# A two-layer hybrid diffusion step on one core: layers written out, norms block by block on two engines, small vectors loaded ahead

### Which function is being tuned?

```python
def _layer(x, cvec, lw, ctx):
    mod = silu(cvec) @ lw["ada_w"] + lw["ada_b"]           # ada_w is 1024 x 6144
    sh1, sc1, g1, sh2, sc2, g2 = split(mod, 6)
    h = rms_norm(x, lw["norm1_g"]) * (1 + sc1) + sh1
    mix, new_ctx = _token_mix(h, lw, ctx)                  # w_in, delta rule, mLSTM, attention, w_out
    x = x + g1 * mix
    h = rms_norm(x, lw["norm2_g"]) * (1 + sc2) + sh2
    return x + g2 * expert_choice_ffn(h, lw), new_ctx      # router, 16 experts of 1024 x 512, top-k tokens each
# after two layers: y = rms_norm(x, final_norm_g) for both groups; the prompt's states are returned too
```

### What does the change do?

1. The loops over layers are Python loops; the `apart` increments are gone.
2. Start-up: SP loads 256 columns of the constants, the vectors, then x. The other 3140 columns are issued behind the first four ada blocks, with a semaphore of their own (`rest_in`), for which GpSimd waits before the delta states and TensorE before the first norm's matmuls. Two more transposes fill banks 0 and 2.
3. The 15 small loads are `load_vectors(l)`: layer 0's at the start, layer 1's after layer 0's router logits.
4. Squares and sums of the first norm run block by block. Layer 0's come right after the transposes of x; those of layer 1 and of the final norm run inside the last combine of the layer before, two blocks behind. A one-column Ln stands ahead of the squares.
5. Products with `rstd` are made per block, and the shift is split: k in 1, 3, 5, 7 (first norm) or 2, 5 (second) on VectorE, the others on ScalarE. The router multiplies k by k, into three banks.
6. Ada rows are copied in one activation over 98 partitions: all four blocks of the first group at once (they share bank 0), and each later block by itself.
7. Tail: one fused VectorE operation for each k.

```diff
+BY_DVE = ((1, 3, 5, 7), (2, 5))
...
-            sp.dma_start(const[:, :], consts).then_inc(start_in, 16)
+            sp.dma_start(const[:, 0:256], consts[:, 0:256]).then_inc(start_in, 16)
...
-            with sp.Fori(0, DEPTH) as l:
+            for l in range(DEPTH):
...
                 i = load_ada(i, 0)
+                if l == 0:
+                    sp.dma_start(const[:, 256:], consts[:, 256:]).then_inc(rest_in, 16)
...
+                if l == 0:
+                    load_vectors(0)
+                    pool.wait_ge(rest_in, 16)
+                else:
+                    pool.wait_ge(T["exc_dve"].sem, T["exc_dve"].before(l))
...
+                if l + 1 < DEPTH:
+                    pool.wait_ge(done["rt_pe"], at("rt_pe", l, "logit"))
+                    load_vectors(l + 1)
...
+            def square_sum(l, w, k, bank):
+                pe.wait_ge(done["nrm_act"], at("nrm_act", l, (f"sq{w}", k)))
+                ins = mm(PS[:, bank, 0:N], ones, norm_sq[:, k, :], start=k == 0, stop=k == KT - 1)
+                if k == KT - 1:
+                    ins.then_inc(T["nrm_pe"].mark(f"ss{w}"), 1)
+
+            def normed(l, w, k):
+                name = "nrm_dve" if k in BY_DVE[w] else "nrm_act"
+                pe.wait_ge(done[name], at(name, l, (f"h{w}", k)))
...
                 for b in range(4):
-                    blk = ada_block(blk, 0, b, b)
+                    blk = ada_block(blk, 0, 0, b)
                 ada_turn(0, 7)
-                pe.wait_ge(done["nrm_act"], at("nrm_act", l, "h0"))
+                if l == 0:
+                    pe.wait_ge(rest_in, 16)
+                for k in range(KT):
+                    normed(l, 0, k)
...
-                pe.sem_inc(apart["pe"], 1)
...
-                for t in range(TILES):
-                    for k in range(KT):
-                        ins = mm(PS[:, 7, 16 * t:16 * t + 16], hT[:, k, 128 * t:128 * t + 128], w_rt[:, k, :],
+                for k in range(KT):
+                    normed(l, 1, k)
+                    for t in range(TILES):
+                        ins = mm(PS[:, 1 + t, 0:NE], hT[:, k, 128 * t:128 * t + 128], w_rt[:, k, :],
                                  start=k == 0, stop=k == KT - 1)
...
-                combine(NE // 2 - 1)
+                for k in range(KT):
+                    combine(NE // 2 - 1, range(k, k + 1))
+                    if k >= 2:
+                        square_sum(l + 1, 0, k - 2, 5)
+                for k in range(KT - 2, KT):
+                    square_sum(l + 1, 0, k, 5)
...
-                for q in range(4):
-                    ins = copy(ada_rows[32 * q:32 * q + 2, 128 * b:128 * b + 128],
-                               PS[32 * q:32 * q + 2, bank, 128 * b:128 * b + 128])
-                ins.then_inc(T["ada_act"].mark(("rows", n, b)), 1)
+                cols = slice(128 * b, 128 * b + 128) if n else slice(0, 512)
+                copy(ada_rows[0:98, cols], PS[0:98, bank, cols]).then_inc(T["ada_act"].mark(("rows", n, b)), 1)
+
+            def squares(l, w, ready):
+                f(idle, K("ones")[:, 0:1], ACT.Ln)
+                for k in range(KT):
+                    ready(k)
+                    f(norm_sq[:, k, :], xT[:, k, :], ACT.Square).then_inc(T["nrm_act"].mark((f"sq{w}", k)), 1)
...
+            def scaled(l, w, k):
+                TT(hT[:, k, :], xT[:, k, :], rstd[:, :], ALU.mult).then_inc(T["nrm_dve"].mark((f"xn{w}", k)), 1)
+
+            def shifted(l, w, k):
+                if k in BY_DVE[w]:
+                    v.drain()
+                    for g, a0, a1 in GROUPS:
+                        n = 2 * (KT * w + k) + g
+                        ins = TS(hT[:, k, a0:a1], hT[:, k, a0:a1], affine[:, n:n + 1], mod[:, 24 * w + k, g:g + 1],
+                                 ALU.mult, ALU.add)
+                    ins.then_inc(T["nrm_dve"].mark((f"h{w}", k)), 1)
...
-            TT(norm_sq, xT, xT, ALU.mult).then_inc(final_dve, 1)
-            v.wait_ge(final_act, 1)
-            TT(hT, xT, over(rstd[:, :], 1, KT), ALU.mult)
-            v.drain()
+            v.wait_ge(done["nrm_act"], at("nrm_act", DEPTH, "sqrt0"))
             for k in range(KT):
-                ins = TS(hT[:, k, :], hT[:, k, :], fin_g[:, k:k + 1], None, ALU.mult)
+                ins = STT(hT[:, k, :], xT[:, k, :], fin_g[:, k:k + 1], rstd[:, :], ALU.mult, ALU.mult)
```

More of the change, by code:

```diff
@@ L236, in build_step @@
         wp = P(2)
+        idle = P(1)
         mx = P(H)
@@ L569, in _ @@
[L569 to L575, removed]
@@ L682, in _ @@
             pe.wait_ge(T["pre_dve"].sem, T["pre_dve"].at(0, "x"))
-            with pe.Fori(0, DEPTH) as l:
+            for l in range(DEPTH):
                 blk = 0
+                if l == 0:
+                    for k in range(KT):
+                        square_sum(0, 0, k, 5)
                 pe.wait_ge(vec_in, 16 * VEC_LOADS + l * (16 * VEC_LOADS))
@@ L1411, in ada_out @@
                     act.wait_ge(done["ada_pe"], at("ada_pe", l, ("tr", n - 1)))
-                for q in range(4):
-                    ins = copy(ada_rows[32 * q:32 * q + 2, 128 * b:128 * b + 128],
-                               PS[32 * q:32 * q + 2, bank, 128 * b:128 * b + 128])
-                ins.then_inc(T["ada_act"].mark(("rows", n, b)), 1)
-            def norm(l, which, sh, a):
-                if which == 0:
-                    act.wait_ge(T["exc_dve"].sem, T["exc_dve"].before(l))
-                    f(norm_sq, xT, ACT.Square).then_inc(T["nrm_act"].mark("sq0"), 1)
-                else:
-                    for k in range(KT):
-                        act.wait_ge(done["mix_dve"], at("mix_dve", l, ("x", k)))
-                        f(norm_sq[:, k, :], xT[:, k, :], ACT.Square).then_inc(T["nrm_act"].mark(("sq1", k)), 1)
-                act.wait_ge(done["nrm_pe"], at("nrm_pe", l, f"ss{which}"))
-                f(rstd[:, :], PS[:, (5, 0)[which], 0:N], ACT.Ln, bias=EPS, scale=1.0 / D)
-                act.drain()
-                f(rstd[:, :], rstd[:, :], ACT.Exp, scale=-0.5).then_inc(T["nrm_act"].mark(f"sqrt{which}"), 1)
-                if which == 0:
-                    for b in range(4):
-                        ada_out(0, b, b)
-                act.wait_ge(done["ada_dve"], at("ada_dve", l, ("mod", which * 2)))
@@ L1451, in _ @@
             act.drain()
-            with act.Fori(0, DEPTH) as l:
+            squares(0, 0, lambda k: None)
+            for l in range(DEPTH):
                 act.wait_ge(done["ada_pe"], at("ada_pe", l, "vec"))
@@ L1694, in _ @@
                         f(sig[:, n % 2, :], PS[:, n % 2, 0:N], ACT.Sigmoid).then_inc(T["mix_act"].mark(("sig", r, c)), 1)
-                norm(l, 1, 24, 1)
+                squares(l, 1, lambda k: act.wait_ge(done["mix_dve"], at("mix_dve", l, ("x", k))))
+                roots(l, 1)
+                shifted(l, 1)
                 act.wait_ge(done["rt_dve"], at("rt_dve", l, "max"))
@@ L1752, in _ @@
             v.drain()
-            with v.Fori(0, DEPTH) as l:
+            for l in range(DEPTH):
                 V.memset(pads, 0.0)
-                norm(l, 0)
+                v.wait_ge(done["nrm_act"], at("nrm_act", l, "sqrt0"))
+                for k in range(KT):
+                    scaled(l, 0, k)
                 def ada_mod(n, bank):
@@ L1777, in _ @@
                 ada_mod(0, 7)
+                for k in range(KT):
+                    shifted(l, 0, k)
                 v.wait_ge(done["gate_pe"], at("gate_pe", l, "proj"))
@@ L2203, in _ @@
                 v.drain()
-                norm(l, 1)
+                v.wait_ge(done["nrm_act"], at("nrm_act", l, "sqrt1"))
+                for k in range(KT):
+                    scaled(l, 1, k)
+                    shifted(l, 1, k)
                 v.wait_ge(done["rt_pe"], at("rt_pe", l, "logit"))
-                lg = PS[:, 7, 0:TILES * NE].rearrange("p (t e) -> p t e", e=NE)
+                lg = PS[:, 1:1 + TILES, 0:NE]
                 RED(smx, lg, AX, ALU.max)
```

113 lines of the change are left out of this document (50 added, 63 removed).

### Where does the old version spend its time?

One profiled execution on the slowest core, in us unless ns is written; L12 is line 12 of the kernel. 1 busy time (PEld: TensorE's weight loads), 2 busy tenths in 40 slices (PEclk: granted clock), 3 DMA queues, 4 the chain that ended last, 5 costly groups with the idle time before them and its releaser, 6 DMA issues.

```text
span 2112.1 us, 30146 instructions
## 1 busy us (share of the span) xinstructions
PE 1865.9 (88%) x11451; PEld 1079.0 (51%) x11451; DVE 726.5 (34%) x1641; ACT 526.3 (25%) x1072; POOL 110.9 (5%) x160
## 2 busy tenths in 40 slices
PE   4988999989999968999778799999999997899995
PEld 2646875455565544333255578645555554533332
DVE  1355431274341132233304554115724211423223
ACT  4253432131350030011043444212214302111101
POOL 2002100001000000000100121000100000000000
PEclk8799999999999969999879899999999999799998
DMA  9222512302214316999842144031041232199990
GB/s 335 104 80 84 180 70 85 80 21 94 76 41 159 119 40 267 428 427 428 328 170 80 41 167 166 20 106 41 26 164 40 80 139 100 40 408 428 427 408 30
DMA packets 95981, 344.69 MB, mean 163 GB/s; under 512 B 21098, under 2 KB 23234, under 8 KB 83424
## 3 DMA queue, kind: packets, MB, share of 16 engines
q1 hardware_dynamic: 92896, 338.36, 41.6%
q0 software_dynamic: 2944, 4.39, 1.0%
HBM read 339.31 MB, written 3.41 MB: 162 GB/s over the span
## 4 chain that ended last, share of the span: by engine, by line
PE 72%; DVE 7%; ACT 7%; issue 5%; DMA 4%; DVEq 2%; PEld 2%; ACTq 1%; PEldq 0%; SPq 0%; POOL 0%; POOLq 0%
PE PS L656 19%; PE PS L1354 10%; PE PS L1378 5%; PE PS L1286 4%; PE PS L663 4%; PE PS L1343 4%; DMA ring<-in_w_expert_up_dram 3%; PE PS L639 3%; PE PS L1064 2%; PE PS L1179 2%; PE PS L1264 2%; PE PS L848 2%; PE PS L862 2%; PE PS L1331 2%; ACT hT L1440 1%
## 5 line engine op out<-in xcount | busy, mean ns | idle before, releaser
L656 PE MATMUL PS<-hT,ring 128*128 128x384 f32 x1600 | 542.2, 495 | 16.3 <-DVE arena L2173 6.0
L656 PEld LDWEIGHTS PS<-hT,ring 128*128 128x128 f32 x1600 | 305.8, 193 | 233.9 <-issue 24.2
L1405 ACT ACTIVATE arena<-PS 128x256 f32<-128x256 f32 (+5 forms) x398 | 168.7, 436 | 560.8 <-PE PS L639 214.8
L1354 PE MATMUL PS<-ring,arena 128*48 128x512 f32 x768 | 225.4, 593 | 1.1 <-DMA ring<-in_w_expert_up_dram 1.1
L1354 PE MATMUL PS<-arena 128*48 128x512 f32 x256 | 112.7, 593 | 3.6 <-DVE arena L2258 2.8
L639 PE MATMUL PS<-const,arena 128*128 128x128 f32 (+2 forms) x551 | 88.4, 290 | 28.9 <-DMA arena<-in_final_norm_g_dram 14.9
L1354 PEld LDWEIGHTS PS<-ring,arena 128*48 128x48 f32 x768 | 65.8, 123 | 77.0 <-issue 77.0
L1343 PE MATMUL PS<-arena 128*128 128x384 f32 x256 | 99.9, 513 | 3.8 <-DVE arena L2281 1.7
L639 PEld LDWEIGHTS PS<-const,arena 128*128 128x128 f32 (+2 forms) x551 | 68.5, 163 | 65.4 <-issue 35.6
L2275 DVE TENSOR_TENSOR arena<-arena,PS 48x512 f32<-48x512 f32 x32 | 22.1, 690 | 224.0 <-ACT arena L1710 224.0
L2267 DVE SCALAR_TENSOR_TENSOR xT<-PS,mod,xT 128x128 f32<-128x128 f32 (+1 forms) x256 | 89.2, 411 | 15.2 <-PE PS L1343 14.3
(11 more groups left out here) (320 smaller groups left out, 2287.0 us busy)
## 6 DMA issues: line engine op xcount, KB each, us to landing
ring<-in_w_expert_up_dram SPq DMA_DIRECT2D x32, 2048.0 KB, 18.4
ring<-in_w_in_dram SPq DMA_DIRECT2D x26, 2048.0 KB, 9.3
ring<-in_ada_w_dram SPq DMA_DIRECT2D x24, 2048.0 KB, 11.1
arena<-in_w_expert_gate_dram SPq DMA_DIRECT2D x16, 2048.0 KB, 13.7
ring<-in_w_expert_down_dram SPq DMA_DIRECT2D x16, 2048.0 KB, 16.3
ring<-in_w_expert_gate_dram SPq DMA_DIRECT2D x16, 2048.0 KB, 14.2
arena<-in_w_expert_down_dram SPq DMA_DIRECT2D x16, 2048.0 KB, 16.8
ring<-in_w_out_dram SPq DMA_DIRECT2D x4, 2048.0 KB, 10.8
```

Source lines behind the costliest of these rows:

```text
L656: ins = mm(out, w[:, k, 128 * c:128 * c + 128], hT[:, k, :], start=k == 0, stop=k == KT - 1)
L1354: ins = mm(PS[64 * n:64 * n + ROWS, u % 2, :], xsT[:, k, u, :], block_view(blk + n)[:, k, :], start=k == 0, stop=k == KT - 1)
L1405: return f(out, in_, ACT.Copy)
```

### How fast was the old version?

| | us |
|---|---|
| median of three runs (lowest, highest) | 2111.95 (2110.11, 2115.28) |
| the profiled execution | 2113.67 |
| its span, first to last instruction | 2112.1 |
| TensorE busy (matmul) | 1865.9, 88% |
| VectorE busy | 726.5, 34% |
| ScalarE busy | 526.3, 25% |
| GpSimd busy | 110.9, 5% |
| granted TensorE clock, mean | 0.952 |

### Did it help?

The edit saved 3.2% of the run time.

The changed kernel took 2044.92 us (median of 4 runs, 2043.12 to 2045.23) where the kernel before took 2112.92 beside it: a ratio of 0.9677, 95% interval 0.9660 to 0.9694. The forecast was 2046.4 with a range of 2032 to 2060. The profiled execution took 2045.23, its span is 2043.2, which is 68.8 under the span before.

The account below looks back on a forecast made before the run. TensorE carries 72% of the chain, DMA 4%, so gains lie where TensorE stands still. Terms 9.7 + 25.5 + 15.6 + 8.3 + 2.5 + 4.0 = 65.6 us off 2113.67, adjusted 1.7 to the median: 2046.4; range 2032 to 2060.

Parts of the forecast that it names:

- Layer start: First layer, start to gate projection: fewer constants ahead of x, one ada copy, split shift; 9.7 us gained, bounds 4.0 to 12.7.
- Layer change: Combine to second layer's gate projection: early vector loads, sums inside the combine; 25.5 us gained, bounds 21 to 27.
- ada 8.35: Step in the layer change: the second layer's first four ada blocks take TensorE 8.35 us.
- Second norm: Norm before the router, both layers: TensorE paces block by block at half clock; 7.8 us each, 15.6 in all.
- the clock stays up: Rival, router and gate projections: shorter pauses leave TensorE at 2.4 GHz; 2028 us, or 2037 if half; chance 0.14.
- Ada copies and loops: Delta steps and layer loops: one ada copy instead of four, 2.5 us; written-out loops, 4 us.
- I cost them at nothing: Router stage: the second layer's vector loads, issued by GpSimd after the logits, were taken to cost 0 us.
- bound of 10.5 us: Router stage: GpSimd's vector-load issues hold up VectorE's top-token picking throughout, 10.5 us lost once, 2057; chance 0.03.
- The start and the layer change keep less: Rival: smaller gains at start, layer change and router, none from registers and copies; 2066 us, half strength 2056; chance 0.15.
- One table: Rival, router norms and tail: one ScalarE table load serves Ln and Exp; 3.8 us more gained, 2042.6; chance 0.03.
- Instruction supply: Rival, both layers: instruction fetch falls behind; 13 stops like the loop jump's eat the gain, 2112 or more; chance 0.03.
- signs that the prediction named as wrong: TensorE waiting for ada or w_in DMA after 45 us, sums awaiting squares singly, VectorE stretched at 763 to 775, longer experts.

Follow-up runs that it names:

- experiment 8: Changed kernel with all 1.7 MB of constants loaded ahead of x, none behind the ada weights; 2049.31 us, ratio 0.9687.
- experiment 5: Changed kernel with the second layer's first w_in loads held until TensorE has used the fourth ada block; 2041.91 us, ratio 0.9658.
- experiment 7: Changed kernel with ScalarE doing all eight scale-and-shift blocks of each norm, none on VectorE; 2052.39 us, ratio 0.9710.
- experiment 9: Changed kernel with router logits tile by tile again, after all eight blocks of the second norm; 2052.76 us, ratio 0.9719.
- experiment 3: Changed kernel with ada blocks of the second and third group copied in four 2-row copies each again; 2048.14 us, ratio 0.9687.
- experiment 1: Kernel before with only its five layer loops written out, extra semaphore increments kept; 2108.91 us, ratio 0.9969.
- experiment 4: Changed kernel with one-column Silu before the experts and Sigmoid before the mLSTM output gates, loading tables early; 2041.59 us, ratio 0.9653.
- experiment 10: Changed kernel with both the early table loads and the held second-layer w_in loads; 2038.10 us, ratio 0.9647.
- experiment 6: Changed kernel with the second layer's fifteen vector loads issued after the experts' last sum; 2056.58 us, ratio 0.9728.
- experiment 2: Kernel before with the layer loops written out and the `apart` increments removed; 2106.48 us, ratio 0.9964.
- experiment 11: Changed kernel with early tables, held w_in loads and the gate projection taken block by block into three PSUM banks; 2032.10 us, ratio 0.9621.

### Why was the prediction right, point by point?

**Layer start: 8.3 for 9.7.** The mechanism was right to a few tenths up to the fourth ada block: transposes at 8.51 (forecast 8.9), fourth block at 36.42 (36), one copy of 0.60, shift 3.61 with VectorE's 2.96 inside. What I missed: TensorE stands 3.0 us ahead of that block, and its 64 matmuls then took 3.24 us at a mean granted clock of 0.56, where the same block takes 1.93 at 1.00 in experiment 8 after a stand of 1.70, and in experiment 5 after one of 3.48:

```profile
38.20 1.93 PE L716 MATMUL PS<-ring,condT 128*2 128x128 f32 x64 [3.48 <-DMA ring<-in_ada_w_dram]
```

So the length of the stand alone does not decide it, and why the clock fell in one trace and not in the other stays open.

**Layer change: 23.0 for 25.5.** The sums ended on time, 11.4 us after the combine's first matmul (forecast 11.2). The undersized step is "ada 8.35": 10.3 us, with 1.82 of stall in it, while w_in's weights were being moved. I had counted its transfers only for the ring, and not as something that runs beside the ada blocks; experiment 5 takes the stall away and finds 8.1. The turn behind it took 1.11 instead of 0.75.

**Second norm: 15.5 for 15.6.** TensorE is the pace at half clock, as experiments 7 and 9 show from both sides; the clock stayed at 0.50 for the 48 records, so the rival "the clock stays up" falls.

**Tail: 9.6 for 8.3.** The fused operations took 0.54 us each, not 0.62, and the transposes behind them 4.69 instead of 5.38. No run takes the tail apart; this is read from the two traces.

**Ada copies and loops: 16.1 for 6.5.** The copies were sized right (2.5 forecast; 2.8 in the two middles at equal clock, experiment 3). The failed step is "I take 4 us; bounds 0 and 12, a fifth of it" for the loops: in the layers' middles alone they are worth 11.3 to 12.8 us. I had taken the share of the sequencers in the chain (DVEq, ACTq) as the measure. No entry of that row would have served: "issue 5%" fell by some 40 us in experiment 1 for 6.6 us of time. What the runs do show is 3.2 us less idle time of TensorE in the first layer's delta steps with the loops alone; which register operations cost it stays open.

**Experts and router: -3.7 for 0.** "I cost them at nothing" failed, but not through the vector loads' bound of 10.5 us. About 2.6 us are the two Silu tables that moved behind a wait (experiment 4), a loss that comes from writing the loops out (experiment 1). The loads cost one operation 0.46 us in the profiled run. In the second layer's router, which has no loads beside it, the broadcast matmuls ran slower (2.07 us at a granted clock of 0.50, against 1.14 before); what set the clock there stays open.

**The port.** The stretched CAST began 0.26 us after GpSimd's issue and ended with it. The Trainium skill (SBUF — State Buffer, section Who interferes with whom) says that between GpSimd and a VectorE instruction in a two-port mode, whichever issues first gets the shared ports for its whole instruction, and names the cast among the operations that can enter such a mode; the trace agrees for this one. It took 0.62 to 0.66 us in seven of the nine traces with these loads in the router stage, 0.26 and 0.17 in the other two (experiments 7 and 10). The searches for the top tokens beside the other fourteen issues took 0.4 us each as before, so my bound of 10.5 us had taken all of VectorE's work for what the section says of some of its operations.

**The rivals.** "The start and the layer change keep less" was right in direction: 3.9 us less there, where its half strength meant 9.6 in all. "One table" falls: the trace still loads Exp's table between Ln and Exp (734.81). "Instruction supply" did not come as thirteen stops; two "issue" stalls stand amid the ada blocks, 1.11 and 1.82 us. Two of the signs that the prediction named as wrong did show, a stretched VectorE operation and a longer stage of experts; they cost 0.5 and 2.5 us, inside the range.

### What carries over to other kernels?

When a loop is written out, look at every ScalarE table load again: a load that stood ahead of a wait can land behind it, and a one-column activation of the next function ahead of the wait brings it back for nothing. Do not read the chain's shares of "issue" or of the sequencers as the price of such an edit: "issue" lost some 40 us of the chain here for 6.6 us of time. Time the loops alone, and look at the idle time of the engine that sets the pace. And a narrow projection behind a norm should take the channel blocks in the order in which they are made: the router gained 5.2 us a layer by that, the gate projection 2 to 3.

### What did the runs show that was not expected?

With transfers of weights beside them, the second layer's ada blocks cost TensorE 1.3 to 1.8 us at one fixed instruction, though the trace shows nothing that it waited for (the changed kernel and experiments 3, 4, 6, 7 and 8). The first layer's stage of experts was 3.4 us longer in experiment 1 than before and the second's 2.0, of which the table explains 1.3 each; the rest was not traced, and with the loops out and the markers gone (experiment 2) the two were 1.5 and 0.2 longer. In experiments 10 and 11 the second layer's experts took 226.8 and 227.1 us, some 2 less than in experiments 4 and 5; that too stays open.
